# High by high products first, low parts waited for where they are used, in a float32 decoder trunk

### What does this kernel compute?

```python
def _trunk(h, ...):                       # two layers, 272 prompt rows and 8 x 8 sample rows (336 columns)
    for l in range(DEPTH):
        hn = _rmsnorm(h, norm1_g[l])
        u = hn @ w_in[l]                                            # 1024 x 1536
        pool_out, pool_buf = _pool_mixer(..., u[..., :POOL_WIDTH], ...)   # windowed means, 4 maps of 128 x 128
        conv_out, conv_buf = _conv_module(..., u[..., POOL_WIDTH:], ...)  # GLU, 31 taps, LayerNorm, silu, @ pw_w
        h = h + jnp.concatenate([pool_out, conv_out], axis=-1) @ w_out[l]
        hn = _rmsnorm(h, norm2_g[l])
        if l % 2 == 0:
            h = h + _swiglu(hn, ffn_w_gate[i], ffn_w_up[i], ffn_w_down[i])
        else:
            h = h + _moe(hn, router_w[i], moe_w_gate[i], moe_w_up[i], moe_w_down[i])   # top 2 of 8 experts
```

### Which lines change?

Each place that called `mm3` for a slot of weights now makes all high by high products of the slot (or half slot, or of one output tile) first, then, as a rule, those with the low activations, then those with the low weights, and each of these is waited for ahead of its own matmuls. The number of matmuls is the same. In the pointwise slot the low activations come last. In `down`, successive matmuls now alternate between two PSUM banks. The square sums of the LayerNorm, so far one stretch of small matmuls, are made in two parts with four matmuls of the slot between them, and the spread behind them stands one contraction tile later. The first slot of the dense SwiGLU and its down projection are changed in the same manner and are left out below. `down_by_halves`, the last down projection, still uses `mm3`.

```diff
--- before.py
+++ after.py
-    VAR_AT = ((0, 1, 2), (1, 1, 5))
+    VAR_AT = ((0, 1, 2), (0, 1), (1, 1, 6))
...
+            def one(out, a, b, start=False, stop=False):
+                return nc.tensor.matmul(out, a, b, start=start, stop=stop)
+
...
-            def project(name_of, n, i, ncol, k_ready, between=None):
-
-                out = group(name_of)
+            def project(name_of, n, i, ncol, xs_from=None, between=None):
+
+                out = group(name_of)[:, 0:T]
                 hi, lo = dense_slot(n, ncol)
                 nk = slot_size(n) // ncol
+                cols = slice(P * i, P * (i + 1))
                 for k in range(nk):
-                    if k_ready:
-                        k_ready(k)
+                    if xs_from is not None:
+                        pe.wait_ge(x_hi_done, xs_from + k + 1)
+                    one(out, hi[:, k, cols], x_hi[:, k, :], start=k == 0)
+                for k in range(nk):
+                    if xs_from is not None:
+                        pe.wait_ge(x_lo_done, xs_from + k + 1)
+                    one(out, hi[:, k, cols], x_lo[:, k, :])
+                low_ready(n)
+                for k in range(nk):
                     if between:
                         between(k)
-                    cols = slice(P * i, P * (i + 1))
-                    ins = mm3(out[:, 0:T], hi[:, k, cols], lo[:, k, cols], x_hi[:, k, :], x_lo[:, k, :],
-                              k == 0, k == nk - 1)
+                    ins = one(out, lo[:, k, cols], x_hi[:, k, :], stop=k == nk - 1)
                 ins.then_inc(mm_done, 1)
 
-            def split_ready(n):
+            def high_ready(n):
+                pe.wait_ge(hi_done, n + 1)
+
+            def low_ready(n):
                 pe.wait_ge(lo_done, n + 1)
...
+                        ks = range(q * KD // 2, (q + 1) * KD // 2)
                         if q:
-                            split_ready(0)
+                            high_ready(0)
+                        else:
+                            pe.wait_ge(half_hi_done, 1)
+                        for k in ks:
+                            pe.wait_ge(x_hi_done, k + 1)
+                            for i in (0, 1):
+                                one(outs[i], hi[:, k, P * i:P * (i + 1)], x_hi[:, k, :], start=k == 0)
+                        for k in ks:
+                            pe.wait_ge(x_lo_done, k + 1)
+                            for i in (0, 1):
+                                one(outs[i], hi[:, k, P * i:P * (i + 1)], x_lo[:, k, :])
+                        if q:
+                            low_ready(0)
                         else:
                             pe.wait_ge(half_lo_done, 1)
                         for i in (0, 1):
-                            cols = slice(P * i, P * (i + 1))
-                            for k in range(q * KD // 2, (q + 1) * KD // 2):
-                                pe.wait_ge(x_lo_done, k + 1)
-                                ins = mm3(outs[i][:, 0:T], hi[:, k, cols], lo[:, k, cols], x_hi[:, k, :], x_lo[:, k, :],
-                                          k == 0, k == KD - 1)
+                            for k in ks:
+                                ins = one(outs[i], lo[:, k, P * i:P * (i + 1)], x_hi[:, k, :], stop=k == KD - 1)
...
-                def square_sums():
+                def square_sums(cs):
 
                     pe.wait_ge(sums_read, SUMS[("var", l)])
-                    for c in range(KC):
+                    for c in cs:
                         pe.wait_ge(ln_sq, KC * l + c + 1)
                         for t in range(3):
                             ins = nc.tensor.matmul(TOKEN_SUMS[:, t:t + 1], z[:, c, TT * t:TT * (t + 1)], ones[:, 0:1],
                                                    start=(c == 0 and t == 0), stop=(c == KC - 1 and t == 2))
-                    ins.then_inc(sums_done, 1)
+                    if c == KC - 1:
+                        ins.then_inc(sums_done, 1)
 
                 n = b + W_AT[5]
                 outs = [group(("win", l, 2 * WIN_ORDER[5] + i)) for i in (0, 1)]
                 hi, lo = dense_slot(n, 256)
+                high_ready(n)
                 for q in (0, 1):
-                    if q:
-                        split_ready(n)
-                    else:
-                        pe.wait_ge(pool_half_lo, l + 1)
                     for i in (0, 1):
                         cols = slice(P * i, P * (i + 1))
-                        for k in range(q * KD // 2, (q + 1) * KD // 2):
+                        ks = range(q * KD // 2, (q + 1) * KD // 2)
+                        for k in ks:
                             if (q, i, k) == VAR_AT[0]:
-                                square_sums()
-                            if (q, i, k) == VAR_AT[1]:
+                                square_sums((0, 1))
+                            if (q, i, k) == VAR_AT[2]:
                                 spread(("spread var", l), 2 * l + 2)
-                            ins = mm3(outs[i][:, 0:T], hi[:, k, cols], lo[:, k, cols], x_hi[:, k, :], x_lo[:, k, :],
-                                      k == 0, k == KD - 1)
+                            one(outs[i][:, 0:T], hi[:, k, cols], x_hi[:, k, :], start=k == 0)
+                            one(outs[i][:, 0:T], hi[:, k, cols], x_lo[:, k, :])
+                        if (q, i) == VAR_AT[1]:
+                            square_sums((2, 3))
+                        if q:
+                            low_ready(n)
+                        else:
+                            pe.wait_ge(pool_half_lo, l + 1)
+                        for k in ks:
+                            ins = one(outs[i][:, 0:T], lo[:, k, cols], x_hi[:, k, :], stop=k == KD - 1)
                         if q:
                             ins.then_inc(mm_done, 1)
-                split_ready(b + S_POOL_W)
+                low_ready(b + S_POOL_W)
                 for g in POOL_ORDER[:2]:
                     pool_map(g)
-                split_ready(b + S_PW)
+                low_ready(b + S_PW)
                 hi, lo = dense_slot(b + S_PW, CW)
                 for pair in range(0, KC, 2):
-                    outs = [group(("pw", l, m)) for m in (pair, pair + 1)]
+                    outs = [group(("pw", l, m))[:, 0:T] for m in (pair, pair + 1)]
+                    col_of = [slice(P * (pair + i), P * (pair + i + 1)) for i in (0, 1)]
+                    for k in range(KC):
+                        if pair == 0:
+                            pe.wait_ge(ln_act, KC * l + k + 1)
+                        for i in (0, 1):
+                            one(outs[i], hi[:, k, col_of[i]], x_hi[:, k, :], start=k == 0)
+                            one(outs[i], lo[:, k, col_of[i]], x_hi[:, k, :])
                     for k in range(KC):
                         if pair == 0:
                             pe.wait_ge(ln_lo, KC * l + k + 1)
                         for i in (0, 1):
-                            cols = slice(P * (pair + i), P * (pair + i + 1))
-                            ins = mm3(outs[i][:, 0:T], hi[:, k, cols], lo[:, k, cols], x_hi[:, k, :], x_lo[:, k, :],
-                                      k == 0, k == KC - 1)
+                            ins = one(outs[i], hi[:, k, col_of[i]], x_lo[:, k, :], stop=k == KC - 1)
                             if k == KC - 1:
                                 ins.then_inc(mm_done, 1)
...
+                        begin = s == 0 and i == 0
+                        if begin:
+                            low_ready(b + S_OUT)
+                        for at, k in enumerate(M_ORDER):
+                            if begin:
+
+                                pe.wait_ge(m_hi_done, KD * l + at + 1)
+                                one(out, lo[:, k, cols], m_hi[:, k, :], start=at == 0)
+                            one(out, hi[:, k, cols], m_hi[:, k, :], start=at == 0 and not begin)
                         for k in M_ORDER:
-                            if s == 0 and i == 0:
+                            if begin:
 
                                 pe.wait_ge(evac, GROUP[("pool", l, k) if k < NG else ("pw", l, k - NG)] + 1)
-                            if l == 1 and (s, i, k) == (3, 1, M_ORDER[7]):
-                                logits(KD - 2)
-                            cols = slice(P * i, P * (i + 1))
-                            ins = mm3(out[:, 0:T], hi[:, k, cols], lo[:, k, cols], m_hi[:, k, :], m_lo[:, k, :],
-                                      k == M_ORDER[0], k == M_ORDER[-1])
+                            ins = one(out, hi[:, k, cols], m_lo[:, k, :], stop=begin and k == M_ORDER[-1])
+                        if not begin:
+                            low_ready(b + S_OUT + s)
+                            for k in M_ORDER:
+                                if l == 1 and (s, i, k) == (3, 1, M_ORDER[4]):
+                                    logits(KD - 2)
+                                ins = one(out, lo[:, k, cols], m_hi[:, k, :], stop=k == M_ORDER[-1])
...
```

(102 more changed lines are left out.)

### Where does the old version spend its time?

How to read it: one execution, slowest core, us unless ns; L and a number is a source line. 1 busy time by engine, 2 the same in 40 slices (tenths; PEclk the granted TensorE clock), 3 DMA queues, 4 the chain that set the end, 5 groups by cost and what they waited for, 6 DMA issues and landing times.

```text
span 1475.7 us, 21169 instructions
## 1 busy us (share of the span) xinstructions
PE 1450.1 (98%) x7899; PEld 1262.1 (86%) x7899; DVE 1176.9 (80%) x975; ACT 913.7 (62%) x742; POOL 197.2 (13%) x225
## 2 busy tenths in 40 slices
PE   9999999999999999999999999999999999999996
PEld 8899999999979988788888888888888888888874
DVE  5877655544686699888888888888898888889987
ACT  5253333333224587777777777777777777777764
POOL 1555000002344361200000000000000000000320
PEclk9999999999999999999999999999999999999998
DMA  7756995353275499999999999999999999999993
GB/s 206 197 180 211 323 303 175 104 167 115 71 231 175 142 362 401 381 396 392 392 372 384 380 379 386 373 385 384 376 386 367 383 393 366 389 383 378 381 376 127
DMA packets 249429, 452.62 MB, mean 307 GB/s; under 512 B 9604, under 2 KB 99780, under 8 KB 249374
## 3 DMA queue, kind: packets, MB, share of 16 engines
q1 hardware_dynamic: 244768, 441.29, 84.1%
q0 software_dynamic: 2960, 9.73, 2.0%
q10 hardware_dynamic: 1646, 0.85, 0.2%
HBM read 425.99 MB, written 25.84 MB: 306 GB/s over the span
## 4 chain that ended last, share of the span: by engine, by line
PE 92%; DVE 2%; DMA 2%; ACT 2%; issue 1%; POOL 1%; DVEq 0%; ACTq 0%; POOLq 0%
PE ps L1701 29%; PE ps L1702 28%; PE ps L1703 28%; PE ps L1880 2%; DMA raw<-in_moe_w_up_dram 2%; PE ps L2112 2%; DVE w_lo L525 1%; ACT w_hi L520 1%; PE ps L1738 0%; PE ps L2092 0%; PE ps L1871 0%; PE ps L1910 0%; PE ps L1963 0%; PE ps L1861 0%; DVE yt L1683 0%
## 5 line engine op out<-in xcount | busy, mean ns | idle before, releaser
L525 DVE TENSOR_TENSOR w_lo<-raw,w_hi 128x2048 fp32r<-128x2048 f32 x336 | 764.3, 2290 | 103.8 <-ACT w_hi L520 102.5
L520 ACT ACTIVATE w_hi<-raw 128x2048 fp32r<-128x2048 f32 x333 | 638.3, 1917 | 123.5 <-PE ps L1703 113.2
L1701 PE MATMUL ps<-w_hi,xg_hi 128*128 128x512 f32 x896 | 350.0, 391 | 0.9 <-DVE w_lo L525 0.8
L1702 PE MATMUL ps<-w_lo,xg_hi 128*128 128x512 f32 x896 | 348.7, 389 | 0.0
L1703 PE MATMUL ps<-w_hi,xg_lo 128*128 128x512 f32 x896 | 348.7, 389 | 0.0
L1701 PEld LDWEIGHTS ps<-w_hi,xg_hi 128*128 128x128 f32 x896 | 168.2, 188 | 37.5 <-DVE w_lo L525 2.9
L1703 PEld LDWEIGHTS ps<-w_hi,xg_lo 128*128 128x128 f32 x896 | 168.2, 188 | 35.1
L1702 PEld LDWEIGHTS ps<-w_lo,xg_hi 128*128 128x128 f32 x896 | 168.2, 188 | 34.4
L1701 PE MATMUL ps<-x_hi,w_hi 128*128 128x336 f32 x580 | 188.7, 325 | 6.3 <-DVE x_lo L1373 3.8
L1702 PE MATMUL ps<-x_lo,w_hi 128*128 128x336 f32 x580 | 185.7, 320 | 0.0
L1703 PE MATMUL ps<-x_hi,w_lo 128*128 128x336 f32 x580 | 185.0, 319 | 0.0
(11 more groups left out here) (289 smaller groups left out, 1543.2 us busy)
## 6 DMA issues: line engine op xcount, KB each, us to landing
raw<-in_moe_w_gate_dram SPq DMA_DIRECT2D x112, 1024.0 KB, 7.5
raw<-in_moe_w_up_dram SPq DMA_DIRECT2D x112, 1024.0 KB, 7.8
raw<-in_moe_w_down_dram SPq DMA_DIRECT2D x112, 1024.0 KB, 7.6
raw<-in_w_in_dram SPq DMA_DIRECT2D x11, 1024.0 KB, 6.7
raw<-in_ffn_w_gate_dram SPq DMA_DIRECT2D x11, 1024.0 KB, 6.2
raw<-in_ffn_w_up_dram SPq DMA_DIRECT2D x11, 1024.0 KB, 7.2
raw<-in_w_out_dram SPq DMA_DIRECT2D x8, 1024.0 KB, 5.5
obuf<-ones SPq DMA_DIRECT2D x15, 512.0 KB, 7.9
```

The costliest lines, as they stand in the source:

```text
L520: nc.scalar.activation(hi, r, ACT.Copy).then_inc(hi_done, 1)
L525: nc.vector.tensor_tensor(lo, r, hi.bitcast(F32), ALU.subtract).then_inc(lo_done, 1)
L1701: nc.tensor.matmul(out, a_hi, b_hi, start=start, stop=False)
L1702: nc.tensor.matmul(out, a_hi, b_lo, start=False, stop=False)
```

### How long did it take before?

| what | value |
|---|---|
| median of 3 runs | 1478.13 us (1477.82 to 1482.05) |
| profiled execution | 1477.47 us, span 1475.7 us |
| TensorE busy | 1450.1 us (98%) |
| VectorE busy | 1176.9 us (80%) |
| ScalarE busy | 913.7 us (62%) |
| chain that ended last, TensorE's share | 92% |
| mean DMA rate | 307 GB/s |

### What did the forecast say?

The prediction took TensorE to bound the kernel; start -1.3, pointwise slots -3, short weight waits -1.0 and clock -1.0 us summed to -6.3 us, giving 1471.8 us, expected between 1468.0 and 1476.0.

### What happened to the run time?

About level: a run takes 0.47% more time than it did.

The changed kernel takes 1486.4 us (median of 7 runs, 1481.98 to 1488.14) against 1479.8 us before (7 runs, 1477.82 to 1482.09): a ratio of 1.0047, 95% interval 1.0038 to 1.0056. It is slower by 6.6 us, where 6.3 us of gain were forecast. Beside other kernels on another chip it took 1484.65 us against 1478.71 us, a ratio of 1.0035 (1.0023 to 1.0047).

What follows compares the result with a forecast made beforehand.

Steps and rivals of the forecast that it cites:

- number and size of the matmuls stay: Whole kernel: the matmuls keep their number and size, so gains can come only at the seams, where TensorE waits.
- The expert passes: Eight expert passes: no slot waits for its low part and matmuls fill all 118.50 us, so moving that wait brings nothing.
- The forecast's way to the slower side: 336 expert slots: up to two more register waits each, 20 ns apiece, +13.4 us, 1485 us; slower by over 0.3%: 0.09.
- The start: Kernel start: eight high by high matmuls fill TensorE's 1.6 us wait for the first low weights, -1.3 us.
- The pointwise slots: Both mixer layers: high products start before the LayerNorm's low output, waited for 3.8 us in all; about -1.5 us a layer, -3 us.
- these waits lie on the path that sets the end: Seams: TensorE's waits there count toward the end time, since everything behind them is dense TensorE work.
- The clock: LayerNorm square sums: two shorter parts avoid or shorten the drop to 1.2 GHz; half a microsecond a layer, -1.0 us.
- 5.3 us of gain: The two mixer layers together: start 1.3, pointwise slots 3.0 and clock 1.0 us gained, a ratio of 0.9964.
- The short waits for low weights: Short TensorE waits for low weights, 1.8 us in the profile before: -1.0 us.

### Why was the prediction wrong?

**The main cause.** The prediction took it that number and size of the matmuls stay, and with them the time of every stretch in which TensorE is never idle. That step failed. In the new order the matmuls of 336 columns take longer on the mean, with no wait in sight. A group of 24 takes 3.693 us when the three products of a contraction tile follow each other, and 3.720 or 3.760 us when all eight high by high products go first: 153.9 ns against 155.0 or 156.7 ns for a matmul. In the dense SwiGLU, 1,584 such matmuls, the first trace of the changed kernel shows 3.9 us for it, at a clock of 1.00 and without a gap, and a second trace of the same kernel 2.3 us. The mixers' projections have the longer steps too, about 1.2 us in all in the first trace. That is 5.1 of the 8.7 us between the two traces; the last expert pass adds 2.2 us, and the seams, gains and losses together, the rest. With the SwiGLU alone put back into the old order the kernel took 1482.14 us (ratio 1.0017 to the kernel before, 1.0007 to 1.0027) where the changed kernel had 1.0047 and, in a repeat, 1.0035: 4.4 or 2.7 us less. With the SwiGLU's new order alone in the old kernel it took 1481.05 us against 1478.71 us (ratio 1.0015, 1.0002 to 1.0028), in a run whose profile has groups of 3.720 us. Why the order changes the step stays open.

**The expert passes: right.** They were held to gain and lose nothing: 542 matmuls of mostly 512 columns in 118.50 us in both traces. With their old order put back the kernel took 1485.83 us (ratio 1.0039, 1.0026 to 1.0052), between the changed kernel's two ratios. The forecast's way to the slower side, 20 ns for each further wait against a register (13.4 us in all, 1485 us), named almost the measured time and was not what happened: the waits cost nothing that the trace shows.

**The start: right, and then lost.** The first matmuls were to gain 1.3 us, as they no longer wait for the first low weights. In the traces the changed kernel goes from 0.4 us behind at its transposes of the tokens to 0.8 us ahead in the first slot, a gain of 1.2 us. By the tap matmuls at 32 us half a microsecond is lost again: the spread of the norm's factor now stands among the low products only, so it runs at 29.69 us (29.72 before) although TensorE is ahead, and the transposes behind it wait for VectorE to evacuate with that factor. The longer steps eat the rest before 72 us.

**The pointwise slots: the lead came, and was worth nothing.** They were to gain 3 us since TensorE waited there for low activations, in all 3.8 us. In layer 0 TensorE does run 2.6 us ahead. But the pool map a few matmuls on needs window sums of GpSimd, and TensorE reached it in the old kernel just as they were done. The last tile made from them ended at 98.78 us before and 98.56 us after, and the output projection began at 100.73 and at 100.33 us: 0.4 us was all that could be gained. The wait moved there (2.9 us in the two layers). The link is tight: in layer 0 the projection begins 1.94 to 1.96 us behind the end of that tile in all three profiles with the mixers' old order, and 1.77 to 1.79 us behind it in all eight others, the one with the pointwise slot's old order among them. With the pointwise slot alone put back into the old order the output projection of layer 0 starts within 0.2 us of the same time, and the kernel took 1482.82 us (ratio 1.0031, 1.0018 to 1.0044), not to be told from the changed kernel's 1.0035 in the repeat. The step that failed is "these waits lie on the path that sets the end": they ran beside a chain that ended as late. The end of that chain, in the kernel before and in the changed kernel:

```profile
97.60 0.78 POOL L713 TENSOR_TENSOR y_pool<-win_sum,pool_ext 128x272 f32<-128x272 f32 x1
98.45 0.33 POOL L715 TENSOR_TENSOR y_pool<-win_sum,pool_ext 128x64 f32<-128x64 f32 x1
...
98.87 0.49 ACT L935 ACTIVATE x_hi<-y_pool 128x336 fp32r<-128x336 f32 x1 [4.07 <-POOLq L718]
```

```profile
97.39 0.76 POOL L713 TENSOR_TENSOR y_pool<-win_sum,pool_ext 128x272 f32<-128x272 f32 x1
98.23 0.33 POOL L715 TENSOR_TENSOR y_pool<-win_sum,pool_ext 128x64 f32<-128x64 f32 x1
98.64 0.48 ACT L935 ACTIVATE x_hi<-y_pool 128x336 fp32r<-128x336 f32 x1 [4.36 <-POOLq L718]
...
99.27 0.40 PE L1706 MATMUL ps<-x_hi,w_hi 128*128 128x336 f32 x1 [1.67 <-ACT x_hi L935]
```

**The clock: the sign was wrong.** Half a microsecond a layer was to come from cutting the square sums, behind which the clock dropped, in two. In layer 0 the two drops of the old kernel, at 81.8 and 92.0 us, 3.4 us each at 1.2 GHz, fell where TensorE had to wait for GpSimd later anyway, and cost little. What the first one costs shows in GpSimd, which waits for the tile (`pool_ext`) that VectorE makes from the slot that the drop slows. It waited 8.15 us in the old kernel, with the drop, and 7.69 us in a kernel with the same mixers whose profile has no drop there (the old kernel with the SwiGLU's new order alone):

```profile
88.64 0.97 POOL L705 TENSOR_TENSOR win_sum<-pool_ext 128x470 f32<-128x470 f32 x1 [8.15 <-DVE pool_ext L1300]
```

```profile
89.22 0.97 POOL L705 TENSOR_TENSOR win_sum<-pool_ext 128x470 f32<-128x470 f32 x1 [7.69 <-DVE pool_ext L1300]
```

The same in all eleven profiles, as the time from the end of GpSimd's first pooled tile of a layer to that of its last:

| mixers | drop right behind the square sums | mixer layers | us |
|---|---|---|---|
| old order | yes | 5 | 27.04 to 27.06 |
| old order | no | 1 | 26.58 |
| new order | yes | 6 | 27.37 to 27.52 |
| new order | no | 10 | 26.77 to 26.93 |

So that drop costs about 0.5 us, the size that the prediction took. But cutting the sums doesn't always prevent it (in the changed kernel's first profile it came in layer 1, at 445.9 us), and in the same state the new order is 0.2 to 0.5 us slower. What sets the end of the seam is thus this last input slot and the window sums behind it, not the pointwise slot.

The larger loss comes behind the new wait, in the output projection, where nothing is waited for: the drop at 101.1 us there cost the changed kernel 1.5 us. Such a drop came in eight of the fourteen mixer layers that were profiled with the new pointwise order, 1.5 us each time, and in none of the eight with the old one.

**What the mixers cost together.** With the mixers' change alone the kernel took 1483.21 us against 1478.71 us (ratio 1.0020, 1.0005 to 1.0035), where the prediction had 5.3 us of gain. The traces show three losses: the longer steps (about 1.2 us), a clock drop of 1.5 us in the layers that have it, and a wait in the first slot of layer 1, which asks for its eighth high tile after seven matmuls and not after 21, and waits 0.4 us for it.

**The short waits for low weights.** They were to give 1 us, and did fall from 1.8 to 0.7 us in all. What of it reached the end can't be told, as the last pass varies by more: in the changed kernel's profile slots of weights landed late while gathers ran, a wait of 2.0 us for `act_f` with a clock drop (1422.1 us) cost 3.8 us in all, and with the expert passes in their old order the kernel fell back by 2.9 us at the same place. So the new order of the expert matmuls isn't needed for it; what sets it stays open.

### What carries over to other kernels?

A wait that a reordering takes away is worth what the next wait on the same engine allows: follow TensorE on to the next tile that another engine makes, and compare the two ends, before a gain is booked. Where an engine is never idle, the order of its work is still a cost: take the step per matmul from the trace for each order, since 3 ns in 154 are 4 us over 1,584 matmuls. And look where a clock drop falls: a drop of 3.4 us ahead of the wait for GpSimd cost about 0.5 us, and the same one behind it 1.5 us. The drops also differ between executions of one kernel, so count them in several profiles.

### What did the runs show of the hardware?

The step of a matmul with 336 columns depends on the order. With high by high, high by low and low by high of one tile in turn, a group of 24 took 3.693 us in every run (3.673 us in the down projection). With eight tiles of one kind in turn it took 3.720 or 3.760 us (down: 3.733 us), each held through a stretch without a gap and both seen in one execution (3.760 us at 43 us, 3.720 us at 113 us of the changed kernel). The changed kernel itself ran gate and up at 3.760 us in one profile and at 3.720 us in another. With the tiles of x 1408 bytes apart and not 1344 it took 3.700 us. Matmuls of 512 columns, whose moving tiles lie 2048 bytes apart, showed 227 ns in both orders. That the places of the moving tiles have a part in it is likely; which rule they follow, and what picks between the two levels, these runs leave open.

So the step of a matmul is not set by its number of columns alone. The weight loads were busy for 140.00 of 140.00 us in that stretch. The Trainium skill, in "TensorE: Matmul & The Clock Gate", section "Back-to-back issue gap", says that in a stream of weight loads and matmuls the spacing is set by both; the trace agrees in so far as both are busy throughout. The same section gives an isolated warm gap of N / 2.4 + 2.5 ns, an estimate of 142.5 ns for 336 columns; here the fastest stretch, the old order in the down projection, has 3.673 us for 24 or 153.0 ns each, and the measurement decides.
